# Nine modulations of a two-layer diffusion block leave the mixing of layer 0 for four other places

## The chip, the cores and the metric

One core of a Trainium2 chip runs the kernel. The metric is the device time of one execution in microseconds (us). The engines are PE (TensorE), DVE (VectorE), ACT (ScalarE), POOL (GpSimd) and SP (SyncE, which here only issues DMA); each runs its own program in order and waits on semaphores. All data are float32.

## The reference

256 context tokens and 256 latent tokens of width 1024 go through two layers. What matters here:

```
shift, scale, gate = adaLN(SiLU(c))       # 6 vectors of 1024 for each layer, for latents (c) and context (c_ctx)
h = rms_norm(x) * (1 + scale1) + shift1
y = concat(retention(h), gqa(h), hgrn2(h), differential(h)) @ w_out     # one input projection feeds all four
x = x + gate1 * y
h = rms_norm(x) * (1 + scale2) + shift2
x = x + gate2 * moe(h)                    # 32 experts, best group, top 2 inside it
out = rms_norm(x)                         # latents only
```

The last layer needs the context only as keys and values: its queries, its output projection and its experts are computed for the 256 latents.

## The kernel before

**Data.** `xT` and `hT` hold the tokens feature-major, 8 tiles of 128 features by 512 tokens (context first). Weights are streamed in units of 1 MB. Dense weights pass through `ring`, six units; a dense load (one modulation, one chunk of the input projection, half of the output projection) is two units. So a load can be issued once the third load ahead of it in the order `DENSE[L]` (lines 170 to 182) has been read by PE: `release_unit` (L511) waits for the PSUM bank of its last reader, then `load_dense` (L487) issues the DMA on SP, in order.

**Modulations.** The six vectors of a layer are computed as 12 modulations (lm, u) of 512 columns: u 0 and 1 are the shift, 2 and 3 the scale, 4 and 5 the gate of the first half of the layer, 6 to 11 those of the second. `modulation` (L604) is 8 float32 matmuls into one bank, which the profile shows as 16; ACT copies the bank to `mod_rows` (`mod_copy`, L1021; two buffers, so copy m waits for the turn of m - 2); `mod_turn` (L615) turns it feature-major with 4 float32 matmuls (8 in the profile); DVE adds the bias (`mod_add`, L1395). Four are computed at the start, the other 20 (`MOD_LATER`, L55: eight of layer 0 and twelve of layer 1) beside the mixing of layer 0.

**Order.** One list, `plan_jobs` (L231), gives the order in which PE fills the eight PSUM banks, job n in bank n modulo 8; each engine's program follows it. Layer by layer: sums of squares (`ss1`), POOL's inverse root, its spread over partitions by PE (`ss1b`), normalisation on DVE and modulation on ACT, the first eight projections, then 20 levels of the HGRN2 scan (`hl`, slots 0 to 19), retention (slots 20 to 23), grouped-query attention (GQA, slots from 24 on, a step each, one softmax row tile a step), differential attention (`df`, from `df_slot`), the output projection (`outp`, `out`), second norm (`ss2`, `ss2b`), routing (`router`, `h2t`, `pos`, `idx`), experts. Each slot carries side work: projections, modulations, rotary, head norms (`side_items`, L134). A modulation of slot s has its copy in slot s + 1 and its turn in slot s + 2.

**Experts.** Tokens are sorted into blocks of 64 rows, one expert each; up to 48 blocks in layer 0 and 40 in layer 1, and 32 are used in each (16 on each of two buffers). Even blocks use the six units of `ring`, odd ones six spare units laid over other tiles. Every engine loops over all pairs of blocks and skips the unused ones; PE and SP do it with Else branches that count the semaphores `used` and `landed` up (L969 to L972, L563 to L570), so that the counts are known when the next layer goes on. ACT writes the rows y to DRAM (L1205), waits for the last stores after its loop and tells POOL (L1214 to L1216), which then gathers two rows for each token (L1346). ACT scales the second, DVE weighs (L1913), PE turns (L979), DVE adds to `xT` (L1928). SP waits for all gathers (L531) before it loads the dense weights of layer 1.

**Expert loads ahead of the table.** Experts 0 and 1 always have a block, so their weights are asked for before routing is done: expert 0 (ring) as the output projection frees units, expert 1 (spare) when the mixing is over (L551 to L553).

## Time and profile before

| | us |
|---|---|
| median of 3 runs | 2064.92 (2064.88 to 2069.6) |
| profiled execution | 2062.75 |
| its span, first to last instruction | 2061.0 |
| PE busy in the span | 1646.5 (80%) |
| DVE, ACT, POOL busy | 535.5, 406.4, 204.4 |
| bytes moved | 538.4 MB, mean 261 GB/s |

How to read it: busy times add up an engine's instructions; matmuls overlap a little, and their ends are modelled. A row of the timeline gives the start, the busy time and the engine, the line of kernel.py (of helpers often: L597 is `mm`), the operation with output and inputs, a count where several are merged, and in brackets the idle time of the engine ahead of it with what ended it. SPq, ACTq, DVEq, PEq and POOLq are the engines' sequencers. The granted clock (PEclk) is 1.00 at 2.4 GHz and 0.50 at 1.2 GHz.

### The profile page before, as it was taken

The page shows a single profiled execution, that of the slowest core. Times are in us where ns is not written, and L with a number is a line of the kernel's source. Part 1 is how long each engine was busy: PE and PEld are TensorE (multiplying, and loading weights), DVE is VectorE, ACT ScalarE, POOL GpSimd, SP SyncE. Part 2 cuts the span into 40 slices and gives each one's busy share as a digit, 9 for nine tenths or more (in the row PEclk, how much of TensorE's full clock was granted, in tenths as well). Part 3 has the DMA queues.
Part 4 walks back from the last instruction along what each step waited for, and adds up shares of the span by engine and source line. Part 5 has one row for each costly group of instructions (what it writes and reads, how often), then busy time and mean ns, then how long its engine had stood idle before and what let it go on. Part 6 is the DMA issues. An engine that isn't in the chain of part 4 may idle for free. (4 is left out here: it accounts for less than half of the span.)

```text
span 2061.0 us, 28611 instructions
## 1 busy us (share of the span) xinstructions
PE 1646.5 (80%) x9586; PEld 891.3 (43%) x9586; DVE 535.5 (26%) x1317; ACT 406.4 (20%) x698; POOL 204.4 (10%) x265
## 2 busy tenths in 40 slices
PE   5999998899858777777774779888859877787774
PEld 3445554444534433333332545554545433333332
DVE  3153732264341011000001233533541101000012
ACT  2231242152211101010111231152321011011011
POOL 2043301000000000000001013200000000000001
PEclk8999997899879999999997799988879999999997
DMA  9823322490449999999995221111149999999993
GB/s 377 287 80 125 127 110 91 163 358 10 190 161 404 409 413 408 409 410 407 403 414 208 103 82 42 74 49 41 62 176 405 416 413 419 417 407 413 416 419 130
DMA packets 86301, 538.40 MB, mean 261 GB/s; under 512 B 12152, under 2 KB 13240, under 8 KB 26208
## 3 DMA queue, kind: packets, MB, share of 16 engines
q1 hardware_dynamic: 69312, 494.44, 59.1%
q0 software_dynamic: 9936, 30.57, 4.5%
q10 hardware_dynamic: 6992, 12.62, 1.6%
q8 instruction: 34, 0.56, 0.1%
q14 instruction: 27, 0.22, 0.0%
HBM read 511.33 MB, written 26.25 MB: 261 GB/s over the span
## 5 line engine op out<-in xcount | busy, mean ns | idle before, releaser
L597 PE MATMUL bank<-ring,featT 128*64 128x256 f32 (+1 forms) x2560 | 370.6, 436 | 97.7 <-DMA ring<-in_w_expert 69.2
L597 PEld LDWEIGHTS bank<-ring,featT 128*64 128x64 f32 x2560 | 176.5, 140 | 280.9 <-DMA ring<-in_w_expert 126.4
L597 PE MATMUL bank<-featT 128*64 128x512 f32 (+5 forms) x1248 | 252.3, 503 | 46.3 <-DVE featT L1907 23.5
L597 PE MATMUL bank<-hT,ring 128*128 128x512 f32 (+1 forms) x672 | 269.6, 560 | 18.6 <-ACT hT L1014 18.6
L1902 DVE TENSOR_TENSOR featT<-featT,bank 128x256 f32<-128x256 f32 x64 | 26.9, 421 | 858.6 <-PE bank L597 845.5
L597 PEld LDWEIGHTS bank<-hT,ring 128*128 128x128 f32 x672 | 133.3, 202 | 143.6 <-issue 127.6
L597 PEld LDWEIGHTS bank<-featT 128*64 128x64 f32 (+2 forms) x1248 | 100.3, 148 | 164.1 <-issue 73.6
L597 PE MATMUL bank<-ring,hT 128*128 128x512 f32 (+1 forms) x256 | 103.7, 559 | 0.0
L597 PE MATMUL bank<-scratch,featT 128*64 128x256 f32 x512 | 63.4, 391 | 39.4 <-DMA scratch<-in_w_expert 38.3
L597 PE MATMUL bank<-featT,ring 128*128 128x512 f32 (+1 forms) x256 | 91.6, 505 | 4.0 <-ACTq L1104 2.2
L1257 POOL TENSOR_TENSOR inv_rms<-mean_sq,minus_half 128x8 f32<-128x8 f32 x22 | 36.0, 1652 | 549.7 <-DVEq L1381 549.7
L1196 ACT ACTIVATE scratch<-bank 128x512 f32<-128x512 f32 x32 | 19.1, 597 | 344.6 <-PE bank L597 344.6
L1196 ACT ACTIVATE featT<-bank 128x512 f32<-128x512 f32 x32 | 19.1, 597 | 306.3 <-PE bank L597 306.3
L993 ACT ACTIVATE featT<-bank 128x512 f32<-128x512 f32 (+3 forms) x50 | 27.0, 540 | 246.9 <-PE bank L597 245.4
L597 PE MATMUL bank<-mats,sq 128*128 128x1 f32 (+1 forms) x376 | 56.3, 275 | 23.4 <-DMA norm<-in_norm 10.8
L1193 ACT ACT_TABLE_LOAD x32 | 41.1, 1283 | 160.9 <-PE bank L597 160.9
L597 PE MATMUL bank<-Wst,featT 128*64 128x256 f32 x512 | 62.0, 384 | 12.9 <-DMA Wst<-in_w_expert 11.9
L1100 ACT ACTIVATE scratch<-bank,stat 128x512 f32<-128x512 f32 (+1 forms) x72 | 44.4, 616 | 134.9 <-DVE stat L1539 131.0
L597 PEld LDWEIGHTS bank<-mats,sq 128*128 128x128 f32 x376 | 55.8, 228 | 34.5 <-ACT sq L1072 11.0
L597 PEld LDWEIGHTS bank<-ring,hT 128*128 128x128 f32 x256 | 48.6, 195 | 45.7 <-issue 29.2
L597 PE MATMUL bank<-Wst,vtok 128*64 128x256 f32 x320 | 49.4, 467 | 22.6 <-DVEq L1701 11.0
L1340 POOL DMA_INDIRECT scratch<-h,idx_now x30 | 27.3, 911 | 388.6 <-issue 388.6
(242 smaller groups left out, 1700.8 us busy)
## 6 DMA issues: line engine op xcount, KB each, us to landing
ring<-in_w_expert SPq DMA_DIRECT2D x192, 1024.0 KB, 28.2
featT<-in_w_expert SPq DMA_DIRECT2D x96, 1024.0 KB, 28.6
ring<-in_w_mod SPq DMA_DIRECT2D x48, 1024.0 KB, 8.4
vtok<-in_w_expert SPq DMA_DIRECT2D x32, 1024.0 KB, 27.1
Wst<-in_w_expert SPq DMA_DIRECT2D x32, 1024.0 KB, 27.9
scratch<-in_w_expert SPq DMA_DIRECT2D x32, 1024.0 KB, 28.1
ring<-in_w_in SPq DMA_DIRECT2D x28, 1024.0 KB, 6.8
y_rows<-zeros POOLq DMA_DIRECT2D x1, 12288.0 KB, 48.9
```

The source lines that it names most:

```text
L597: return pe.matmul(out, lhsT, rhs, start=start, stop=stop, skip_group_check=True, **kw)
L993: st.did(act.activation(out, in_, func, **kw), done)
L1100: st.did(act.activation(prob[:, made % 3, m, 0:keys], bank(key)[:, 0:keys], ACT.Exp, bias=stat[:, s4, 1:2], scale=d ** -0.5, accum_out=sta ...
L1193: act.activation(sg, banks[2][:, 0:256], ACT.Silu).then_inc(sem("sg", L), 1)
L1196: act.activation(ysb[odd], banks[5][:, :], ACT.Copy).then_inc(sem("y_read", L), 1)
L1257: did(pool.tensor_tensor(inv_rms[:, n % 4, :, :], mean_sq[:, n % 4, :, :], minus_half[:, :, :], ALU.pow), sem("inv_rms"))
L1340: pool.indirect_dma_start(xg[odd][0:usual, :], None, d["h2"], bass.IndirectOffsetOnAxis(idx_now[0:usual, odd:odd + 1], 0)).then_inc(sem("g ...
L1902: dve.tensor_tensor(hm, sg, banks[3][:, 0:256], ALU.mult).then_inc(sem("hm", L), 1)
```

## The change

Of the 20 later modulations, 11 stay beside the mixing of layer 0 (`MOD_SIDE`), one slot of each four or so. Three (`MOD_LAST`, layer 1's u 3 to 5) go behind the output projection of layer 0: one between `ss2` and `ss2b`, two behind `h2t`, with turns behind `ss2b` and `pos`. Six (`MOD_AFTER`, layer 1's u 6 to 11) go into the beginning of layer 1's dense order: three behind the experts of layer 0, while the rows are gathered, one between `ss1` and `ss1b`, two behind `ss1b`, with turns behind `ss1b` and behind the first and the second projection. With them: the semaphores `landed`, `used` and `spare_landed` exist once for each layer, so the Else branches of PE and SP go; the first six units of layer 1 are issued as the last block of layer 0 gives each unit free, ahead of the wait for the gathers; expert 0's loads in layer 0 come behind expert 1's, for its ring units now hold `MOD_LAST`; POOL and not ACT waits for the y stores. Other semaphores are merged across layers and uses, with the same order of work.

```diff
+MOD_AFTER = MOD_LATER[14:]
+MOD_SIDE, MOD_LAST = MOD_LATER[:11], MOD_LATER[11:14]
...
-        mods = [4, 5, 10, 11, 17, 18, 23] + [GQA_SLOT + x for x in (0, 4, 6, 8, 10, 12, 14, 16)] + [df + x for x in (0, 1, 3, 5, 6)]
+        mods = [4, 10, 17, 23] + [GQA_SLOT + x for x in (4, 8, 12, 15)] + [df + x for x in (1, 3, 5)]
...
-    order = [("mod", 0, u) for u in range(MOD_FIRST)] if L == 0 else []
+    order = [("mod", *lu) for lu in ([(0, u) for u in range(MOD_FIRST)] if L == 0 else MOD_AFTER)]
...
-    return order + [("out", L, i) for i in range(2)]
+    order += [("out", L, i) for i in range(2)]
+    return order + ([("mod", *lu) for lu in MOD_LAST] if L == 0 else [])
...
+LAST_MODS = {
+    "out": [("mod", 0)], "ss2b": [("modT", 0)], "h2t": [("mod", 1), ("mod", 2)], "pos": [("modT", 1), ("modT", 2)]}
+AFTER_MODS = {
+    "experts": [("mod", 0), ("mod", 1), ("modT", 0), ("mod", 2), ("modT", 1), ("modT", 2)],
+    "ss1": [("mod", 3)], "ss1b": [("modT", 3), ("mod", 4), ("mod", 5)],
+    "first": [("modT", 4)], "second": [("modT", 5)]}
...
 SP
-                elif n >= RING:
-                    sp.wait_ge(used[n % RING], n // RING + spare_loads[L])
+                elif L:
+                    sp.wait_ge(used_in[L - 1][n % RING], blocks + ring_loads[L - 1])
...
                 if L:
+                    load_dense(sp, L, 0, RING, n)
                     sp.wait_ge(sem("y_all_gathered"), 1)
-                load_dense(sp, L, RING if L == 0 else 0, 2 * len(DENSE[L]))
+                load_dense(sp, L, RING, 2 * len(DENSE[L]))
...
-                load_expert(0, 0, None)
+                if L:
+                    load_expert(0, 0, None)
                 sp.wait_ge(sem("mix_read"), L + 1)
                 load_expert(1, 1, None)
+                if L == 0:
+                    load_expert(0, 0, None)
...
 PE
+                if L == 0:
+                    pe.wait_ge(sem("y_read", L), n + 1)
+                    modulate_columns(mods_after("experts"))
...
 ACT
+                else:
+                    for lu in MOD_AFTER[3:4]:
+                        mod_copy(*lu)
                 modulate(L, 0, [0, 1], sem("h_ready"))
+                if L:
+                    for lu in MOD_AFTER[4:6]:
+                        mod_copy(*lu)
...
-                act.wait_ge(sem("y_stored", L, 0), ((n + 1) >> 1) * 32 + 32)
-                act.wait_ge(sem("y_stored", L, 1), (n >> 1) * 32 + 32)
-                act.sem_inc(sem("y_all"), 1)
+                if L == 0:
+                    for lu in MOD_AFTER[:3]:
+                        mod_copy(*lu)
...
 POOL
-                pool.wait_ge(sem("y_all"), L * PER_LAYER["y_all"] + 1)
+                pool.wait_ge(sem("y_stored", L, 0), ((n + 1) >> 1) * 32 + 32)
+                pool.wait_ge(sem("y_stored", L, 1), (n >> 1) * 32 + 32)
+                pool.sem_inc(sem("gather_turn"), 1)
...
 DVE
                 normalized((L, "ss1b"), 0, sem("h_ready"), L * PER_LAYER["h_ready"])
+                if L:
+                    for lu in MOD_AFTER[3:6]:
+                        mod_add(*lu)
...
+                if L == 0:
+                    for lu in MOD_AFTER[:3]:
+                        mod_add(*lu)
                 weigh(0)
                 weigh(1)
```

## Rows read from the trace of the kernel before

**Rows 1.** The page, activity in 40 slices of 51.5 us.

```profile
PE   5999998899858777777774779888859877787774
PEclk8999997899879999999997799988879999999997
DMA  9823322490449999999995221111149999999993
```

**Rows 2.** Busy us (instructions) of PE, PEld, DVE, ACT, POOL; clock, DMA share, GB/s.

```profile
346.00:409.70 63.70, 55.10 (x249) 27.38 (x248) 18.18 (x49) 11.81 (x26) 3.27 (x2) 0.79 0.32 132
409.70:429.80 20.10, 18.13 (x130) 8.96 (x128) 9.03 (x31) 9.96 (x23) 0.00 (x0) 1.00 0.76 298
432.50:463.20 30.70, 29.64 (x198) 14.87 (x196) 24.78 (x83) 19.91 (x53) 0.00 (x0) 0.92 0.92 364
1106.00:1130.00 24.00, 0.20 (x2) 0.00 (x0) 3.85 (x3) 5.99 (x6) 7.73 (x8) 0.59 0.52 182
```

**Rows 3.** Timeline of PE, layer 0: a modulation and a turn.

```profile
251.93 1.92 PE L597 MATMUL bank<-ring,ccs 128*32 128x512 f32 x16
280.20 0.95 PE L597 MATMUL bank<-mod_sel,mod_rows 128*128 128x2 f32 x8
```

**Rows 4.** Timeline of PE and DVE at slots 5, 11 and 18.

```profile
156.44 1.16 PE L597 MATMUL bank<-scratch 64*128 64x128 f32 x16 [1.19 <-DVEq L1634]
...
209.52 0.84 DVE L1627 TENSOR_TENSOR scratch<-scratch,featT 128x256 f32<-128x256 f32 x1
211.30 1.16 PE L597 MATMUL bank<-scratch 64*128 64x128 f32 x16
...
257.93 2.00 PE L597 MATMUL bank<-scratch 64*128 64x256 f32 x16 [1.13 <-DVEq L1634]
```

**Rows 5.** Timeline of SP and PE around the wait for a modulation's weights.

```profile
388.13 52.20 SPq L497 DMA_DIRECT2D ring<-in_w_mod  x20
...
395.40 3.64 PE L597 MATMUL bank<-ring,ccs 128*32 128x512 f32 x16 [4.78 <-DMA ring<-in_w_mod]
398.97 2.07 PE L597 MATMUL bank<-featT 64*128 64x512 f32 x2
402.87 4.96 PE L597 MATMUL bank<-Wst,vtok 128*64 128x256 f32 x24 [0.78 <-ACT Wst L993]
...
408.39 1.12 PE L597 MATMUL bank<-featT 64*128 64x512 f32 x2
429.79 2.81 PE L597 MATMUL bank<-Wst,vtok 128*64 128x256 f32 x24 [0.78 <-ACT Wst L993]
```

**Rows 6.** Timeline of PE (a turn) and DVE (its one wait in the differential steps).

```profile
336.09 1.84 PE L597 MATMUL bank<-mod_sel,mod_rows 128*128 128x2 f32 x8
...
441.66 0.17 DVE L1398 TENSOR_TENSOR modT<-bank,b_mod 128x8 f32<-128x8 f32 x1 [1.09 <-PE bank L597]
```

**Rows 7.** Timeline of PE, layer 0: out products' end, spread of the second norm, pos.

```profile
549.41 3.00 PE L597 MATMUL bank<-mats,sq 128*128 128x1 f32 x24
...
554.75 2.05 PE L597 MATMUL bank<-mats,inv_rms 128*128 128x128 f32 x8 [2.34 <-POOL inv_rms L1257]
...
577.36 1.87 PE L597 MATMUL bank<-mask,mats 128*128 128x160 f32 x10 [3.97 <-DVEq L1767]
```

**Rows 8.** Windows (columns as rows 2), then timeline and chain behind the experts.

```profile
1095.00:1100.00 5.00, 3.55 (x32) 1.89 (x30) 0.00 (x0) 0.38 (x1) 0.00 (x0) 1.00 0.61 254
1110.00:1115.00 5.00, 0.00 (x0) 0.00 (x0) 0.00 (x0) 1.03 (x1) 0.82 (x1) 0.54 0.00 0
...
1107.96 0.99 ACTq L1205 DMA_DIRECT2D y_rows<-scratch  x2
1114.18 0.96 POOL L1346 DMA_INDIRECT featT<-y_rows,rows_of_token  x1 [55.58 <-ACTq L1216]
1130.08 5.74 PE L979 MATMUL bank<-mats,featT 128*128 128x128 f32 x32 [23.88 <-PEq L972]
1130.58 1.28 DVE L1913 SCALAR_TENSOR_TENSOR featT<-featT,gk 128x1024 f32<-128x1024 f32 x1 [1.17 <-ACT featT L1220]
...
2029.65 0.02 ACTq L1216
```

**Rows 9.** Timeline of PE and ACT, first norm and first projections of layer 1.

```profile
1150.26 2.04 PE L597 MATMUL bank<-mats,inv_rms 128*128 128x128 f32 x8 [2.66 <-POOL inv_rms L1257]
1161.16 43.44 PE L597 MATMUL bank<-hT,ring 128*128 128x256 f32 x128 [8.86 <-ACT hT L1014]
1166.81 0.38 ACT L993 ACTIVATE featT<-bank 128x256 f32<-128x256 f32 x1 [5.70 <-PE bank L597]
1170.27 0.38 ACT L993 ACTIVATE featT<-bank 128x256 f32<-128x256 f32 x1 [3.07 <-PE bank L597]
```

More of the change, by code:

```diff
@@ L76 @@
     qk_arg=18, qk_exp=18, dec=16, dec_free=8, mix_read=1, x_mixed=8,
-    mask=1, idx=1, table=1, scores=1, scores_T=1, y_all=1,
+    mask=1, idx=1, table=1, scores=1, scores_T=1,
     x_done=8, one_hots=1, normed=6)
@@ L160, in side_items @@
         slots[GQA_SLOT + 3 + x].append(("osb", x))
-    for slot, lu in zip(mods, MOD_LATER):
+    assert L or len(mods) == len(MOD_SIDE)
+    for slot, lu in zip(mods, MOD_SIDE):
         slots[slot].append(("mod", *lu))
@@ L198, in softmax_pair, with pairs_ahead, norm_number @@
     return n // len(tts), tts[n % len(tts)]
+def pairs_ahead(L):
+    return sum(HEADS * len(token_tiles(x)) for x in range(L))
+def norm_number(name, L):
+    return 2 * L + (name == "ss2")
 def side_jobs(L, slot):
@@ L228, in softmax_jobs, with last_mods, mods_after, mod_jobs @@
     return jobs
+LAST_MODS = {
[4 more added lines that the diff above has]
+    "first": [("modT", 4)], "second": [("modT", 5)]}
+def last_mods(L, stage):
+    return [(what, *MOD_LAST[n]) for what, n in LAST_MODS[stage]] if L == 0 else []
+def mods_after(stage):
+    return [(what, *MOD_AFTER[n]) for what, n in AFTER_MODS[stage] if n < len(MOD_AFTER)]
+def mod_jobs(items):
+    return [(lm, what, u) for what, lm, u in items]
 def plan_jobs():
@@ L241, in plan_jobs @@
         else:
-            jobs.append((L, "ss1b"))
-        jobs += [(L, *x) for x in PROJ_FIRST + PROJ_LEAD]
+            jobs += [(L, "ss1b")] + mod_jobs(mods_after("ss1b"))
+        for n, x in enumerate(PROJ_FIRST + PROJ_LEAD):
+            jobs.append((L, *x))
+            if L and n < 2:
+                jobs += mod_jobs(mods_after(("first", "second")[n]))
         for m in range(LEVEL_STEPS):
@@ L701, in project @@
                     end(ins, (L, *item))
-                for item in PROJ_FIRST + PROJ_LEAD:
+                for n, item in enumerate(PROJ_FIRST + PROJ_LEAD):
                     project(item)
+                    if L and n < 2:
+                        modulate_columns(mods_after(("first", "second")[n]))
                 def rotate(f):
@@ L965, in _ @@
                 with pe.Fori(0, nb // 2) as pair:
[L966 to L972 removed]
+                    with pe.If(pair * 2 < n):
+                        experts_block(pair, 0)
+                        with pe.If(pair * 2 + 1 < n):
+                            experts_block(pair, 1)
+                if L == 0:
+                    pe.wait_ge(sem("y_read", L), n + 1)
+                    modulate_columns(mods_after("experts"))
                 for n, g in enumerate(segs):
```

134 lines of the change are left out of this document (75 added, 59 removed).

## The prediction

> **What bounds the kernel now.** I read the page first (activity in 40 slices), then the busy time by stage, then the order of PE's instructions around each modulation, then its waits. In the slices [rows 1] the span falls into four parts: two stretches in which DMA is at 9 tenths and some 410 GB/s (the experts of layer 0 and of layer 1), and ahead of each a stretch in which PE is at 7 to 9 tenths and DMA mostly low. The expert stretches are bound by their weights: 32 blocks of 6 MB in each layer. Nothing in the change alters their bytes, so their length stays. The mixing of layer 0 is PE's: in the three windows of its softmax part PE is busy 55.1 of 63.7, 18.1 of 20.1 and 29.6 of 30.7 us [rows 2], so PE work taken out there can shorten the path, as far as another engine is not as full. DVE is nearly that in the third window (24.8 of 30.7, without counting gaps between its instructions). Between the two layers lie 24.0 us in which PE does 0.2 us of work [rows 2]: room to put work into.
>
> **What the change does to PE's queue.** Of 20 later modulations nine leave the mixing of layer 0: three go into the second norm and routing of layer 0, three behind its experts, three into the first norm and projections of layer 1. One modulation is 16 matmuls in 1.92 us and one turn (modT) 8 in 0.95 us [rows 3], at the full clock: 2.87 us; at the half clock 3.64 [rows 5] and some 1.84 [rows 6]. Nine are 25.8 us of full-clock PE work. What each gives back depends on what is late next; the slots by the old numbering:
>
> 1. Scan levels, slots 5, 11, 18. Behind slot 5's modulation the next level still waited 1.19 us, and behind slot 18's 1.13 us, both for DVE's level factors [rows 4]: there the 1.92 us only lengthen a wait, worth 0. Behind slot 11's the level at 211.30 did not wait; DVE's last factor before it began at 209.52 and took 0.84 us, so it was ready at 210.36 and 0.94 us come back. The three turns stand beside projections, where PE is the late one: 3 x 0.95. Sum 3.8 us (bounds 2.9, and 8.6 if none is covered).
> 2. First softmax slots. The modulation of GQA's slot 0 and its turn: 1.92 + 1.84 (at the half clock, [rows 6]); of slot 6: 1.92 + about 1.0. ACT and DVE are far from full here (11.8 and 18.2 of 63.7 us, [rows 2]). 6.7 us (bounds 3, 6.7).
> 3. A stall goes. The modulation of GQA's slot 8 waited 4.78 us for its weights: SP could issue them only at 388.13, when the last projection out of the ring's slot was over [rows 5]. In the new order the third dense load ahead of slot 8's modulation is the one of slot 23, read long before, and the next modulation (slot 12) has the projection's slot with some 20 us to spare; going through the whole new order by that rule I find no load released late. So the 4.78 us go. With them goes what follows: PE ran at the half clock up to 407.8; modulation, two scores and the weighted values took 3.64 + 2.07 + 4.96 us, where the same at the full clock takes 1.92 + 1.12 + 2.81 [rows 3, 5], 4.8 us, and the transposes between them 0.5. Together 10.1; since softmax's own chain can show in place of the stall I take 9 (bounds 4.8, 10.1).
> 4. GQA's tail (slots 10 to 16: four modulations and four turns become two and two). PE loses 2 x 2.87, about 5.8 us of 20.1. ACT is busy 10.0 and DVE 9.0 us in this window [rows 2], in a chain scores, maximum, exponential, scaling, turn that goes round the engines, so not all comes back: 4 us (bounds 0, 5.8).
> 5. Differential attention, first eight steps: slots 0 and 6 lose theirs, 5.7 us of PE. DVE sat idle once for 1.09 us [rows 6] and saves two additions of 0.17 us with their gaps; it is then full. 2 us (bounds 0, 5.7).
>
> Mixing of layer 0: 3.8 + 6.7 + 9 + 4 + 2 = 25.5 us.
>
> **Where the nine land.**
> 6. Second norm and routing of layer 0. The first sits between the sum of squares and its spread, where PE waited 2.34 us for POOL's inverse root; its weights come early. At the full clock 1.92 us fit. Two sit ahead of "pos", where PE waited 3.97 us for DVE's mask, and 3.84 us fit [rows 7]. The turns wait for ACT's copies; PE's next work is then 9 us away. The additions on DVE lie in its waits for PE. Experts 0's weights, asked for at 455 to 550 before, now follow expert 1's and the reading of the last three modulations, about 554 to 578; the first block began at 599.5, after they land. 0 us (cost 4.6 if all three run at the half clock, 3.64 each; gain 1 if the work keeps the clock up for the spread, which took 2.05 us).
> 7. Behind the experts. PE's Else branches over the 16 unused blocks (48 slots, 32 used) go: PE stood 23.88 us there [rows 8]. That wait itself was covered: DVE's last weighing began at 1130.58 and took 1.28, so no addition could start before 1131.86. The gain is in the store's wait: ACT issued the last y rows from 1107.96 for 0.99 us, ran through its 8 unused pairs, and POOL's first gather began only at 1114.18 [rows 8]. POOL now waits for the stores itself, its unused pairs long behind it. In layer 1 ACT had 4 unused pairs, and its wait had ended 0.7 us ahead of 2029.65 with stores issued some 2.5 us before that [rows 8], so a store lands in at most 2.4 us or so: POOL starts near 1111.3, 2.9 us earlier, and the whole chain of gathers, weighings and additions with it. Against it: PE's three modulations start when its own 8 unused pairs are through (ACT's took some 5 us for 8, so about 1110.8); at the half clock for the first two, then full, with turns: until about 1123.6. DVE adds them, then weighs four times by about 1.3: 1129.3, where the gathers alone would let it end at 1128.9 and before it ended at 1131.86. Gain 2.5 us (bounds: a loss of 1 with all at the half clock, 2.9). The six loads are asked for as the last block frees each unit, 1093 to 1106, when DMA is at 0.61 and falling to nothing [rows 8].
> 8. First norm of layer 1. One modulation in POOL's 2.66 us wait (PE is at the half clock there: the spread took 2.04): 3.64 costs 1.0 us. Turn, modulation, modulation lie in the 8.86 us before the first projection [rows 9]. ACT copies one ahead of its modulate work, on time, and two behind it, ahead of the first evacuation, which is not yet due. Two turns between the projections cost 1.9 us. Their own ring slots delay the projections' weights to about 1149, due at 1159: covered by 3 us. PE comes to the projections warm; the first two took 5.65 and 3.46 us by ACT's copies behind them at 1166.81 and 1170.27 [rows 9], so 2.2 come back. Net cost 0.7 us (bounds: cost 5, gain 2).
> 9. The end: POOL waits for itself, at most 0.9 us; 0.5 us.
>
> Sum: 25.5 + 0 + 2.5 - 0.7 + 0.5 = 27.8 us. The profiled execution took 2062.75 us (span 2061.0, 1.75 around it), 2.2 below the median; its sum gives 2035, and from the median of 2064.92 I forecast **2037 us**.
>
> **Rivals.**
> - *The chains bind.* PE gives its time back as waits on DVE and ACT, and the slow stretch stays. For it: the two level waits and DVE's 24.8 of 30.7 us. Against: no other PE wait over 2 us in the windows but the stall. Terms then 3.8 + 3.3 + 4.8 + 0 + 0, and 2.3 from the rest: 14 us, 2051.
> - *Nothing is covered.* Terms 1 to 5 at their upper bounds, 36.9, and 2.9 + 0.9 - 0.7: 40 us, 2025. The level waits speak against it.
> - *Contention at the handover.* 6 MB of weights run beside the last store and 4 MB of gathers; 10 MB at some 410 GB/s are 24 us, and from 1104 that ends at 1128.6, in balance; were the weights served first, the gathers would end some 10 us later than they now would. 2047. DMA at 0.61 and less from 1095 on speaks against it. The Trainium skill (Trainium Kernel Development and Optimization, Key Constraints) says that transfers of all issuing queues run on the same 16 engines and interleave; by that, this is the rule to fear, and it gives the 1128.6 above, since an interleaving shares the delay out.
> - *Slower: the clock.* With less work between softmax steps PE waits more and is granted 1.2 GHz instead of 2.4. The stretch after the stall shows it: 0.79 in that window, 1.00 in the next with its four modulations [rows 2]. Each microsecond of full-clock work that turns slow costs one, so it decides from 28 us on; the full-clock work of windows two and three without the modulations is some 36 us, and with 10 before them 46: 2064.9 - 27.8 + 46 = 2083. Against: the work between steps stays over 80% of each step, and the longest new wait is near 1 us. The Trainium skill (TensorE: Matmul & The Clock Gate, HAM oscillation) warns of just this, idle gaps that throw the array back to the half rate, each to be warmed up again; the trace agrees on the stall, and by that rule terms 4 and 5 would turn into costs.
>
> **How the numbers follow.** Forecast 0.62, chains 0.17, nothing covered 0.10, contention 0.06, clock 0.05. The range 2027 to 2051 holds the first, the second up to its value, contention, and a fifth of the third. No change is anything within 0.3% (6.2 us) of 2064.92. The first four are faster by more, less a tail of the second: 0.91; 0.04 same; 0.05 slower.
>
> **What would show it.** The last out product's end in layer 0 (549.4 before, [rows 7]) should come near 524: that is terms 1 to 5, and beyond 538 the chains win. No DMA wait on PE in 350 to 470. Experts of layer 0 start 25 us earlier and are as long. From the last expert matmul to the first projection of layer 1, 55 us before, about 53. Layer 1's mixing as before. I am wrong if PE's clock in the differential steps falls to 0.7 or less, or if the first block waits for weights.

## The result: 2051.3 us, half of the gain that was forecast

The changed kernel takes 2051.27 us (median of 4 runs, 2050.66 to 2055.23) against 2064.9 for the kernel before (4 runs beside it, 2060.9 to 2069.6): ratio 0.9939, 95% interval 0.9921 to 0.9958. That is 13.6 us faster; 27.8 were forecast, and the range ended at 2051, a quarter of a microsecond below what was measured. The profiled execution took 2050.86 us with a span of 2049.1, which is 11.9 less than the span of before. The direction was right; the size was not.

The page of the changed kernel, in 40 slices as in [rows 1]:

```profile
PE   6989998989878777777776979888859877777784
PEclk9999997889979999999997889998879999999996
DMA  9821211441679999999998411211159999999993
```

The expert stretches look as they did. DMA's burst in the ninth slice has become a 4 (it was a 9), and in the two slices ahead of the first expert stretch it reads 6 and 7 instead of 4 and 4. The clock's low slices, the seventh and eighth (309 to 412 us), are as low as they were, though the stall is gone, and the ninth reads 8 for 9.

To see where the time went, take the start of the modulation in scan slot 4 as the zero (149.11 us before, 146.22 after). Up to there the two kernels do the same work, and the difference is not the change's: five kernels with one and the same code up to that point (the changed one and four of the experiments) reach it at 145.6, 146.2, 147.9, 149.9 and 150.3 us. So 2.9 of the 11.9 us are the start's, and 9.0 are to be explained:

| stretch | before | after | gain | forecast |
|---|---|---|---|---|
| slot 4's modulation to the projection behind slot 18 | 110.74 | 110.98 | -0.2 | 3.8 (step 1) |
| on to the stall's place (first softmax slots) | | | 2.6 | 6.7 (step 2) |
| the stall and what follows | | | 11.1 | 9 (step 3) |
| GQA's tail | | | 2.2 | 4 (step 4) |
| differential steps, to the out products' end | 119.62 | 119.62 | 0.0 | 2 (step 5) |
| second norm and routing, to the first rows turned for the experts | 48.17 | 48.16 | 0 | 0 (step 6) |
| experts of layer 0 | 510.38 | 511.38 | -1.0 | 0 |
| last y store's issue to the first gather | 6.22 | 7.89 | -1.7 | 2.5 (step 7) |
| first gather to the first projection, and on to the third | 46.98 | 50.79 | -3.8, then -1.5 | -0.7 (step 8) |
| layer 1 from there | | | 1.4 | 0.5 (step 9) |

The third of step 1's three turns (0.95 us) stands behind slot 18's projection, so by place step 1's row has 2.8 us of the forecast and step 2's 7.7.

**The stall is gone.** Timeline of PE in the changed kernel around the place of [rows 5] (start us, duration, engine, line, operation, out<-in, idle time before it):

```profile
374.03 8.73 PE L637 MATMUL bank<-hT,ring 128*128 128x512 f32 x16
384.33 1.92 PE L637 MATMUL bank<-ring,ccs 128*32 128x512 f32 x16
388.67 2.81 PE L637 MATMUL bank<-Wst,vtok 128*64 128x256 f32 x24 [0.78 <-ACT Wst L1050]
398.41 3.64 PE L637 MATMUL bank<-ring,ccs 128*32 128x512 f32 x16
```

No wait for a DMA is left, the modulation takes 1.92 instead of 3.64 us and the weighted values 2.81 instead of 4.96: step 3 as it was worked out. But the projection ahead takes 8.73 us, where the last one before took 7.03, and the next modulation 3.64: the slow stretch has not gone from the kernel, it has moved in pieces to where work was taken out.

**The scan.** First before, then after, the stretch around slot 5, whose modulation left:

```profile
153.33 1.92 PE L597 MATMUL bank<-ring,ccs 128*32 128x512 f32 x16
157.53 7.13 PE L597 MATMUL bank<-hT,ring 128*128 128x512 f32 x16
```

```profile
153.53 2.08 PE L637 MATMUL bank<-scratch 64*128 64x128 f32 x16 [3.02 <-DVEq L1709]
155.54 9.20 PE L637 MATMUL bank<-hT,ring 128*128 128x512 f32 x16
164.57 0.95 PE L637 MATMUL bank<-mod_sel,mod_rows 128*128 128x2 f32 x8
```

The wait for DVE's factors grew from 1.19 to 3.02 us, as step 1 said: the modulation had been free. What it did not say is in the next two figures: the level takes 2.08 instead of 1.16, and the projection 9.20 instead of 7.13. From slot 4's modulation to the turn behind that projection are 18.35 us, 15.39 before. Taking 1.92 us of work out made this stretch 3.0 us longer.

**Behind the experts.** Timeline of the changed kernel, to be laid beside [rows 8, 9]:

```profile
1075.57 13.45 SPq L538 DMA_DIRECT2D ring<-in_w_mod  x6
1090.45 0.98 ACTq L1274 DMA_DIRECT2D y_rows<-scratch  x2
1093.06 3.64 PE L637 MATMUL bank<-ring,ccs 128*32 128x512 f32 x16 [4.41 <-issue]
1098.34 0.96 POOL L1417 DMA_INDIRECT featT<-y_rows,rows_of_token  x1 [57.54 <-DMA y_rows<-scratch]
1101.98 3.51 PE L637 MATMUL bank<-ring,ccs 128*32 128x512 f32 x16 [1.41 <-DMA ring<-in_w_mod]
1110.92 3.65 PE L1036 MATMUL bank<-mats,featT 128*128 128x128 f32 x16 [3.54 <-DVE featT L1993]
1116.42 3.65 PE L1036 MATMUL bank<-mats,featT 128*128 128x128 f32 x16 [1.84 <-DVE featT L1993]
1149.13 5.41 PE L637 MATMUL bank<-hT,ring 128*128 128x256 f32 x16 [4.51 <-ACT hT L1071]
```

POOL now waits for the store itself, as forecast, and waits longer: 7.89 us from the store's issue, where ACT's detour had taken 6.22. The six loads of layer 1 were asked for between 1075.6 and 1089.0 us, ahead of that store; PE waited for the last of them until 1101.98, 3.6 us after the first gather. The 32 transposes of y run in two groups of 16 with 1.84 us between them instead of one group of 32, and from the start of the sum of squares to the first projection are 27.51 us, 23.95 before.

### The profile page after: what moved, and what is told of

It is laid out like the page before. It is cut to its first block and busy times, and to the rows that moved or that the text cites. A ratio compares the mean times of both kernels' runs of the same rounds, so it can differ in the third digit from the quotient of the medians.

```text
span 2049.1 us, 28068 instructions
## 1 busy us (share of the span) xinstructions
PE 1659.7 (81%) x9586; PEld 898.4 (44%) x9586; DVE 535.4 (26%) x1317; ACT 406.5 (20%) x698; POOL 204.6 (10%) x265
## 5 line engine op out<-in xcount | busy, mean ns | idle before, releaser
L637 PE MATMUL bank<-scratch,featT 128*64 128x256 f32 x512 | 62.5, 386 | 39.5 <-DMA scratch<-in_w_expert 39.5
L637 PE MATMUL bank<-mats,sq 128*128 128x1 f32 (+1 forms) x376 | 64.5, 298 | 23.2 <-DMA norm<-in_norm 11.2
L637 PEld LDWEIGHTS bank<-mats,sq 128*128 128x128 f32 x376 | 64.2, 260 | 34.3 <-DMA norm<-in_norm 11.2
L637 PE MATMUL bank<-scratch 64*128 64x128 f32 (+1 forms) x496 | 47.3, 329 | 27.8 <-DVEq L1709 27.8
## 6 DMA issues: line engine op xcount, KB each, us to landing
Wst<-in_w_expert SPq DMA_DIRECT2D x32, 1024.0 KB, 27.8
```

The costliest lines, as they stand in the source:

```text
L637: return pe.matmul(out, lhsT, rhs, start=start, stop=stop, skip_group_check=True, **kw)
```

## The experiments

Each of twelve kernels was timed in five rounds beside the kernel before, four to a batch: 2066.1 us for it in the first, 2064.3 in the second, 2063.2 in the third. The table has the stages of each kernel's trace in us: (a) slot 4's modulation to the positions' matmuls of the routing, (b) from there to the first rows that PE turns for the experts, (c) last y store's issue of layer 0 to the first gather, (d) on to layer 1's first sum of squares, (e) on to its first projection.

| kernel | a | b | c | d | e | median | ratio, 95% interval |
|---|---|---|---|---|---|---|---|
| before | 428.25 | 20.22 | 6.22 | 23.03 | 23.95 | | |
| after | 409.82 | 23.03 | 7.89 | 23.28 | 27.51 | 2051.3 | 0.9939, 0.9921 to 0.9958 |
| x1_stall | 419.77 | 20.77 | 6.22 | 23.56 | 26.49 | 2055.7 | 0.9955, 0.9936 to 0.9974 |
| x2_side14 | 409.51 | 21.56 | 7.87 | 23.10 | 27.02 | 2050.4 | 0.9929, 0.9901 to 0.9956 |
| x3_store_first | 411.27 | 22.64 | 3.35 | 40.24 | 27.17 | 2065.7 | 0.9996, 0.9977 to 1.0015 |
| x4_burst | 410.95 | 21.69 | 7.78 | 24.34 | 24.03 | 2050.7 | 0.9933, 0.991 to 0.9956 |
| x5_fill | 407.57 | 20.58 | 8.10 | 23.40 | 25.61 | 2047.6 | 0.9927, 0.9902 to 0.9952 |
| x6_side17 | 424.79 | 20.66 | 7.96 | 23.35 | 25.79 | 2057.7 | 0.9968, 0.9952 to 0.9984 |
| x7_idxturn | 410.88 | 22.87 | 7.91 | 24.61 | 25.61 | 2050.9 | 0.9946, 0.9923 to 0.9969 |
| x8_all | 424.61 | 22.81 | 3.35 | 36.40 | 23.06 | 2069.5 | 1.0029, 1.0012 to 1.0046 |
| x9_turns | 409.74 | 22.14 | 7.79 | 23.52 | 27.35 | 2051.7 | 0.995, 0.9932 to 0.9969 |
| x10_best | 409.93 | 20.86 | 7.93 | 24.65 | 24.03 | 2047.0 | 0.9923, 0.9894 to 0.9953 |
| x11_side14 | 409.57 | 22.72 | 7.80 | 24.94 | 24.49 | 2045.2 | 0.9926, 0.9898 to 0.9954 |
| x12_late | 422.38 | 20.12 | 3.28 | 22.67 | 26.59 | 2052.2 | 0.9955, 0.993 to 0.998 |

Column (a) tells how far one trace can be trusted: after, x3, x4, x7 and x9 have the same code there and read 409.7 to 411.3. Column (b) of after, x2, x3, x4 and x5, the same code too, reads 20.6 to 23.0.

**x1_stall: the stall alone.** The kernel before; the modulations of GQA's slots 8 and 10 are taken from slots 10 and 11.

```diff
-... [GQA_SLOT + x for x in (0, 4, 6, 8, 10, 12, 14, 16)] ...
+... [GQA_SLOT + x for x in (0, 4, 6, 10, 11, 12, 14, 16)] ...
```

> The kernel before with one edit: the modulation of GQA's slot 8 moves to slot 11 and that of slot 10 stays, so that no weights of a modulation are late; all 20 stay in the mixing. Theory 1 (most of what the change gained in the mixing is this stall and the half clock behind it, 11.1 us between the profiles): the DMA wait of 4.78 us is gone, the weighted values behind it take 2.8 instead of 5.0 us, about 10 us faster than before, 2055. Rival (the gain is the PE work that left): under 5 us faster, 2060 to 2065.

Measured: 10.5 us below the kernel before in its batch, and 8.5 us earlier at the routing's positions with all twenty modulations still in place. So the stall alone gives most of what the change gains in time, and 8.5 of its 18.4 us in (a); moving nine modulations elsewhere brings the other 9.9 us there and loses a good part of them again further on. The intervals of x1_stall and of the changed kernel overlap, so their times alone do not tell them apart.

**x2_side14: three modulations back in the scan.** The changed kernel; the three of layer 1's norm return to slots 5, 11 and 18 (the three of the routing and the three behind the experts stay where the change put them).

```diff
-MOD_AFTER = MOD_LATER[14:]
-MOD_SIDE, MOD_LAST = MOD_LATER[:11], MOD_LATER[11:14]
+MOD_AFTER = MOD_LATER[17:]
+MOD_SIDE, MOD_LAST = MOD_LATER[:14], MOD_LATER[14:17]
...
-        mods = [4, 10, 17, 23] + ...
+        mods = [4, 5, 10, 11, 17, 18, 23] + ...
```

> The kernel after with three modulations put back into the mixing of layer 0, at scan slots 5, 11 and 18; three stay behind the experts, none are left in the first norm of layer 1. Theory 1 (in the scan levels DVE's factors set the pace, so taking a modulation out there only makes PE wait and lose its clock): the mixing takes the same time within 1 us, and the beginning of layer 1 gets back what the three cost it (3.6 us between the last addition and the third projection, in part the clock): 2 to 5 us faster than after, 2046 to 2049. Rival (each modulation is PE time on the path): the mixing 3 x 2.87 = 8.6 us longer, the kernel 3 to 6 us slower than after, 2054 to 2057.

Measured: (a) is 409.51, not longer than after's 409.82, with 8.6 us more PE work in it (three modulations and three turns, [rows 3]); the time is 2050.4. What step 1 sold for 3.8 us is worth nothing. That three modulations fit in at no cost pointed to the clock, and x5_fill tests that.

**x5_fill: work that nobody needs.** The changed kernel, with 16 matmuls of a modulation's shape in slots 5, 18, 24 (GQA's 0) and 30 (GQA's 6), the places that the change emptied. Nobody reads their result.

```diff
+        for slot in (5, 18, 24, 30):
+            slots[slot].append(("fill", slot))
...
+                            for half in range(2):
+                                for q in range(4):
+                                    ins = mm(ps[32 * q:32 * q + 32, :], ccs[:, 4 * half + q, :], hT[:, 4 * half + q, :],
+                                             half == 0, half == 1, tile_position=(0, 32 * q))
```

> The kernel after with PE work that computes nothing used (a modulation's 16 matmuls, on other data, with no weights loaded, no copy and no turn) at four places in layer 0 from which the change had taken a modulation: scan slots 5 and 18, GQA slots 0 and 6. Theory 1 (PE waits for DVE there anyway, and its longer waits bring the half clock to what follows): in the scan the added 1.92 us lie in the wait (3.0 and 3.3 us become 1.2), and the projection behind slot 5 takes 7.1 us instead of 9.2: the stretch from slot 4 to slot 7 is 2 us shorter although it holds more work; in the softmax slots each costs at most its 1.9 us. The kernel as fast as after or up to 4 us faster. Rival (PE work on the path): 4 x 1.92 = 7.7 us slower.

Measured: with 7.7 us more work (four times 1.92) the routing is reached 2.2 us earlier than after, and the time is 2047.6. PE at slot 5 in x5_fill:

```profile
150.87 1.92 PE L640 MATMUL bank<-hT,ccs 128*32 128x512 f32 x16
153.98 1.16 PE L640 MATMUL bank<-scratch 64*128 64x128 f32 x16 [1.19 <-DVEq L1721]
```

The wait is back at 1.19 and the level at 1.16, to the hundredth the figures of [rows 4], and the turn behind the next projection comes 15.40 us after slot 4's modulation. The windows of the scan and of the first softmax slots (busy us of PE with its instructions, PEld, DVE, ACT, POOL; granted clock, DMA share, GB/s), first after, then x5_fill:

```profile
146.20:316.00 169.80, 154.65 (x774) 87.27 (x772) 84.07 (x171) 46.93 (x58) 38.90 (x51) 0.95 0.26 100
316.00:388.70 72.70, 65.49 (x257) 33.10 (x257) 20.55 (x59) 16.38 (x38) 6.55 (x4) 0.81 0.07 26
```

```profile
146.60:314.70 168.10, 156.59 (x822) 86.13 (x820) 85.30 (x174) 48.55 (x62) 39.08 (x51) 0.97 0.26 101
314.70:386.00 71.30, 64.06 (x272) 32.95 (x271) 19.74 (x55) 14.81 (x33) 6.55 (x4) 0.86 0.07 26
```

In the second line of each pair PE has 15 recorded matmuls more in x5_fill and 1.4 us less busy time; the clock is 0.86 instead of 0.81. The fourteen traces together show at which slots this repeats, whatever else their kernels do:

| place | work in the slot | slot empty |
|---|---|---|
| slot 5: the projection behind it | 7.13 us in nine traces | 7.76 to 9.29 in five |
| slot 18: the level and the projection behind it | 2.00 and 7.13 in nine | 2.60 to 3.44 and 7.34 to 8.18 in five |
| GQA's slot 6: the projection behind it | 7.03 in five | 8.73 in nine |

That is the cause at these three places: in a slot where PE waits, a modulation is not only free, it pays for the clock of what follows. At GQA's slot 0 nothing of the kind shows: the projection at 333.82 took 8.72 us in the changed kernel, and 8.49 before, with a modulation in the slot.

x10_best has the same mixing code as x5_fill. It repeats the scan (107.13 us from slot 4's modulation to the projection behind slot 18; x5_fill 107.14, the five kernels without work in slots 5 and 18 110.9 to 111.0) but not the softmax slots, where its clock is 0.82 and the gain is lost again; its (a) is 409.93:

```profile
313.90:388.30 74.40, 67.21 (x271) 34.27 (x270) 19.75 (x55) 14.80 (x33) 6.55 (x4) 0.82 0.07 25
```

So over the whole mixing the fills bring between 0 and 3 us; that 7.7 us of work cost nothing is seen twice.

**x6_side17: six of the nine back in the mixing.** None is left behind the experts or in the norm.

```diff
-        mods = [4, 10, 17, 23] + [GQA_SLOT + x for x in (4, 8, 12, 15)] + ...
+        mods = [4, 5, 10, 11, 17, 18, 23] + [GQA_SLOT + x for x in (0, 4, 8, 10, 12, 14, 16)] + ...
```

> The kernel after with all six modulations of MOD_AFTER put back into the mixing (17 there, 3 in the second norm and routing): none behind the experts, none in the first norm. The order of loads has no late one. Theory 1: the mixing is 2 to 5 us longer than after (two of them stand in GQA's tail, where a modulation cost 1.1 us, one in GQA's slot 0), the handover and the first norm are 5 to 8 us shorter: 2 to 5 us faster than after. Rival (the six were well placed): the mixing 6 x 2.87 = 17 us longer, the kernel some 8 us slower than after.

Measured: 2057.7, 6.4 us slower than after (the two intervals just touch); this expectation failed. The handover and the first norm gave 1.6 us to the first projection, 1.2 of it in the sum of squares, but (a) is 15 us longer: 5.5 in GQA's tail, 5.6 in the differential steps, 2.5 ahead of the tail and 2.0 in the second norm, less 0.6 elsewhere. The windows of GQA's tail and of the first differential steps, after and then x6_side17:

```profile
388.70:411.30 22.60, 20.17 (x110) 9.66 (x110) 10.05 (x32) 9.96 (x23) 0.00 (x0) 0.85 0.79 313
411.30:445.20 33.90, 30.10 (x172) 15.36 (x172) 24.40 (x81) 18.71 (x51) 0.00 (x0) 0.82 0.60 234
```

```profile
391.60:419.70 28.10, 26.13 (x158) 12.31 (x158) 10.49 (x34) 10.55 (x24) 0.00 (x0) 0.88 0.96 389
419.70:459.20 39.50, 38.34 (x172) 18.11 (x173) 24.69 (x81) 19.30 (x52) 0.00 (x0) 0.62 0.54 211
```

In the tail the two modulations and two turns (48 matmuls) cost 5.5 us: they have nothing to hide behind, and that part of step 4 was right. In the differential steps the two kernels run the same modulations, 172 matmuls each, and PE is busy for 30.1 us in one and 38.3 in the other: clock 0.82 and 0.62. In the kernel before the same steps with five modulations, 220 matmuls, took 32.3 us at 0.93:

```profile
429.80:463.20 33.40, 32.34 (x220) 16.78 (x220) 24.78 (x83) 20.50 (x54) 0.00 (x0) 0.93 0.92 367
```

33.4, 33.9 and 39.5 us for five, three and three modulations: here the clock outweighs the work. It is not chance: x8_all and x12_late, with x6_side17's mixing, repeat the stretch (39.6 us, clock 0.62), and the nine kernels with the changed kernel's tail take 33.9 to 34.0 at 0.81 or 0.82. In x6_side17 the last two modulations of the tail already ran slowly, 3.60 and 3.13 us. So what stands in the tail decides the clock of the steps behind it; which part of it does, with the same three modulations and four turns in the stretch, no run here settles.

**x3_store_first: is it the transfers?** The changed kernel; SP asks for the six units of layer 1 only when the y rows are stored.

```diff
+                    sp.wait_ge(sem("y_landed"), 1)
                     load_dense(sp, L, 0, RING, n)
...
+                if L == 0:
+                    pool.sem_inc(sem("y_landed"), 1)
```

> The kernel after; SP issues the six units for the modulations behind the experts only when the last y rows are stored. Theory 1 (the last y store took 6.9 us to land because it shares the DMA engines with these six loads): the first gather starts within 3 us of the store's issue instead of 6.9. The three modulations behind the experts then wait for their weights, landing beside 4 MB of gathers, and DVE's weighing comes later: 3 to 10 us slower than after in total. Rival (a store behind the experts takes 7 us whatever runs beside it): the first gather stays where it is.

Measured: store to gather 3.35 us instead of 7.89, so the six units beside it cost the store 4.5 us. The time is 2065.7 all the same, because now the gathers run beside the loads from their start. SP, POOL and PE in x3_store_first:

```profile
1098.46 3.09 SPq L538 DMA_DIRECT2D ring<-in_w_mod  x6
1099.16 0.96 POOL L1420 DMA_INDIRECT featT<-y_rows,rows_of_token  x1 [53.13 <-DMA y_rows<-scratch]
1106.97 3.32 PE L638 MATMUL bank<-ring,ccs 128*32 128x512 f32 x16 [12.97 <-DMA ring<-in_w_mod]
1131.80 6.28 PE L1037 MATMUL bank<-mats,featT 128*128 128x128 f32 x32 [3.07 <-DVE featT L1996]
```

The first transpose comes 32.6 us after the first gather, 12.6 in the changed kernel. The rows of DMA issues (size, count, median us from issue to landing), x3_store_first over 1086 to 1125 us, and after over the same window:

```profile
featT<-y_rows,rows_of_token POOLq DMA_INDIRECT x8, 17.3
```

```profile
featT<-y_rows,rows_of_token POOLq DMA_INDIRECT x8, 6.1
```

**x4_burst: one group of transposes.** The changed kernel; PE waits for all four weighed tiles before it transposes.

```diff
-                        pe.wait_ge(sem("y_tok"), 4 * L + 2 * n + 2)
+                        pe.wait_ge(sem("y_tok"), 4 if L == 0 else 4 * L + 2 * n + 2)
```

> The kernel after; PE starts turning the y rows of layer 0 only when all four token tiles are weighed, so that its 32 transposes come in one piece, as they did before. Theory 1 (the sum of squares took 13.8 instead of 10.4 us because PE had waited between two short bursts and went into it at the half clock): the sum of squares takes about 10.4 us again, less 1 us for the later start: 2 us faster than after. Rival (the clock does not depend on how the transposes are packed): sum of squares 13.8 us, up to 1 us slower.

Measured: the 32 transposes take 5.30 us instead of twice 3.65, and the sum of squares behind them, the same 64 matmuls, 10.63 instead of 13.79:

```profile
1117.47 5.30 PE L1036 MATMUL bank<-mats,featT 128*128 128x128 f32 x32 [8.59 <-DVE featT L1993]
1124.04 10.63 PE L637 MATMUL bank<-mats,sq 128*128 128x1 f32 x64 [1.26 <-ACT sq L1063]
```

The windows of that sum, the changed kernel and then x4_burst, differ in the clock, 0.50 and 0.67 (0.69 in the kernel before):

```profile
1121.62:1135.40 13.78, 13.78 (x68) 13.77 (x72) 2.90 (x6) 4.26 (x7) 0.00 (x0) 0.50 0.63 263
1124.04:1134.60 10.56, 10.56 (x65) 10.54 (x65) 2.90 (x6) 4.26 (x7) 0.00 (x0) 0.67 0.68 286
```

From the start of the sum to the first projection are 24.03 us, 23.95 in the kernel before, with three modulations in between that the kernel before did not have. All fourteen traces tell the two apart: from the end of the sum to the first projection are 13.2 us in the five kernels without modulations in the norm (x2, x6, x8, x11, x12), 13.6 in before and x1_stall, and 13.4 to 13.7 with three, but for x3_store_first (14.4). So the modulations in the norm cost under 0.6 us up to the projection, and 3.4 of the 3.6 us by which (e) grew were the clock's in the sum of squares; the late start takes 1.1 back. How far the grouping sets that clock is less sure than one pair makes it look: the sum took 9.8 to 12.9 us in the seven traces with one group of transposes and 11.9 to 13.8 in the seven with two. The whole kernel is 2050.7, no measurable change.

**x7_idxturn and x9_turns: the routing.** In the changed kernel the turns of the last two modulations waited for ACT and came in front of the indices' matmuls, and (b) was 2.8 us longer than before. x7_idxturn puts them behind those matmuls on PE, with their additions on DVE behind the indices' cast; x9_turns moves the additions behind the index columns as well.

```diff
-        jobs += ... + [(L, "pos")] + mod_jobs(last_mods(L, "pos")) + [(L, "idx")]
+        jobs += ... + [(L, "pos"), (L, "idx")] + mod_jobs(last_mods(L, "pos"))
```

> The kernel after; in layer 0's routing PE turns the last two modulations behind the index matmuls instead of ahead of them, and DVE adds them after it has copied the indices. Theory 1 (ACT's copies were late, since its h stores take 7 us beside the experts' weights, and PE's index matmuls stood behind the turns): from pos to the first row transpose 20.2 us as before the change instead of 23.0, all later 2.5 us earlier. Rival (the stores themselves, or the gathers, are late): no change there.

> The kernel after, with the PE turns of the last two modulations behind the indices' matmuls and VectorE's two additions moved behind the copies of the index columns and the table of experts (in x7_idxturn they stood in front of those copies, which came 4.4 us after the indices' cast instead of 1.4). Theory that the routing's loss is these two turns alone (3.54 us at half clock, first on TensorE's way to the indices, then on VectorE's): from the positions' matmuls to the first row transpose 20.2 us as before instead of 23.0, first block at about 576.3, time 2.7 below after (2048). Rival, that a transfer or ScalarE is late next: again 22.9, time as after.

Measured: in both the indices' matmuls come 10.40 us after the positions' instead of 13.63. In x7_idxturn the gain was spent on DVE, whose two additions held up the index columns by 3 us: an edit that moved the cost and did not test it. In x9_turns the columns are in time and POOL's first gather is not; first x9_turns (ACT's last store of h, the columns, the gather), then the kernel before:

```profile
567.72 0.33 ACTq L1239 DMA_DIRECT2D h<-scratch  x1
573.67 0.21 DVE L1932 COPY idx_now<-idx 64x1 int32<-64x1 int32 x2 [1.20 <-issue]
578.11 1.04 POOL L1409 DMA_INDIRECT featT<-h,idx_now  x1 [39.37 <-issue]
```

```profile
578.41 0.33 ACTq L1173 DMA_DIRECT2D h<-scratch  x1
591.98 0.20 DVE L1855 COPY idx_now<-idx 64x1 int32<-64x1 int32 x2 [1.20 <-issue]
593.97 1.04 POOL L1340 DMA_INDIRECT featT<-h,idx_now  x1 [39.36 <-issue]
```

Before, the gather follows the columns by 1.99 us; in x9_turns by 4.44, and it follows the last store of h by 10.4 us (x11_side14: 10.5, x10_best: 11.3). In after, x2, x3, x4, x5 and x9 alike the gather follows the last store by 10.33 to 10.39 us, wherever the turns stand, and that store is issued 6.4 to 9.0 us after the positions' matmuls, 1.05 in the kernel before; (b) goes up and down with it. The rival held: the turns and the stores of h were late by almost the same, and the stores alone are enough. The row of DMA issues says why the stores are late, before and then after:

```profile
h<-featT ACTq DMA_DIRECT2D x3, 512.0 KB, 2.6
```

```profile
h<-featT ACTq DMA_DIRECT2D x3, 512.0 KB, 8.7
```

In the changed kernel expert 1's weights are asked for from 531.6 us on, two units of expert 0's behind them and its last four at 554.1, since the last modulations use the ring until then; the stores are issued between 551.2 and 565.0. In the kernel before, all of these loads were asked for by 553.2, and the first store only at 572.5. The windows of the stores (columns as above), before and after: DMA share 0.52 and 1.01.

```profile
572.00:582.00 10.00, 3.26 (x23) 2.92 (x21) 6.91 (x28) 3.98 (x7) 0.00 (x0) 0.80 0.52 210
```

```profile
551.00:567.00 16.00, 6.78 (x56) 3.85 (x55) 12.21 (x48) 4.87 (x9) 0.00 (x0) 0.75 1.01 400
```

**x8_all: everything that seemed to help.** x6_side17 with the edits of x4, x7 and x3 together.

> The kernel after with 17 modulations in the mixing, as the run with 17 alone, and three more edits: the turns behind the index matmuls, the y rows of layer 0 turned in one piece, and the first six units of layer 1 issued when the y rows are stored. Theory 1 (each of the four costs found is real and they add up): 2.5 us from the turns, 4.5 from the store, 2 to 3 from the sum of squares at the full clock, and 2 to 5 from the modulations: 10 to 14 us faster than after, 2037 to 2041. Rival (the costs stand beside one another and only the longest counts): under 6 us faster.

Measured: 2069.5, slower than the kernel before; this failed by far. Column (d) says where: the burst and the late turns did what they did alone ((e) is 23.06), but from the first gather to the sum of squares are 36.4 us. The loads stood beside the gathers, as in x3_store_first, whose loss I had put on its modulations' waiting for weights. Here no modulation waits, and it is lost again: the eight gathers of layer 0 landed after 17.3 us in the median, 6.3 in the kernel before. That reading led to x12_late.

**x12_late: loads behind the gathers.** x6_side17, with the wait for the gathers ahead of the first six units, as in the kernel before.

```diff
+                    sp.wait_ge(sem("y_all_gathered"), 1)
                     load_dense(sp, L, 0, RING, n)
-                    sp.wait_ge(sem("y_all_gathered"), 1)
```

> As x6_side17 (17 modulations in the mixing, none behind the experts or in the norm), but the six units of layer 1 are issued only after the y rows are gathered, as in the kernel before. Theory that transfers beside the y rows' store and gathers slow them: store issue to first gather 3.4 instead of 8.0, gathers landing in 5.8, first y transposes 19 us after the last store issue (x6_side17 21.5, x8_all 33.2), time 2 to 3 below x6_side17's 2057.7 (2055). If the store and the gathers are slow for another reason than the shared transfers: 8 us and no gain. If the units then land too late for the first projection: a wait on in_w_in ahead of it and a time above x6_side17.

Measured: 2052.2, 5.5 below x6_side17, but in another batch: the ratios are 0.9955 and 0.9968 with overlapping intervals, so the times do not show the gain. The trace does, in its place: (c) and (d) together are 25.95 us, 31.31 in x6_side17. In x12_late:

```profile
1101.76 0.99 ACTq L1274 DMA_DIRECT2D y_rows<-scratch  x2
1105.04 0.96 POOL L1417 DMA_INDIRECT featT<-y_rows,rows_of_token  x1 [52.80 <-DMA y_rows<-scratch]
1117.88 3.63 PE L1036 MATMUL bank<-mats,featT 128*128 128x128 f32 x16 [17.88 <-DVE featT L1993]
1120.05 2.98 SPq L538 DMA_DIRECT2D ring<-in_w_in  x6
```

The store lands in 3.28 us and the first transpose follows it by 16.1, 21.5 in x6_side17 (I had said 19), 22.1 in the kernel before. The units land in time: nothing waits for them. From the last store to the first projection are 52.5 us, the shortest in the table (53.2 before, 58.7 after). So step 7's first half, POOL waiting for the store itself, is worth 2.9 us as forecast, when nothing runs beside the store.

**x10_best and x11_side14: do the gains add up?** x10_best is the changed kernel with the fills, the burst and the late turns. x11_side14 has real modulations in slots 5, 11 and 18 in their place, fills in 24 and 30, and none in the norm.

> After, with three edits that touch different stages: dummy matmuls in slots 5, 18, 24 and 30 (x5_fill: 2.7 earlier at the out products' end), the later turns of x9_turns (2.8), and layer 1's y transposes in one burst (x4_burst: 3 in the sum of squares). If the gains add up, 8 us below after in the first layer's and the norm's milestones and a time of 2042 to 2044. If each is taken back by the next wait (ScalarE's hT, the expert weights, the gathers): 2047 to 2050.

> As x10_best, but slots 5, 11 and 18 hold real modulations again (the three that the norm of layer 1 has in after), with dummy matmuls only in slots 24 and 30. The norm of layer 1 then holds no modulation: its first projection comes 23 rather than 28 us after the sum of squares starts. Theory (modulations in the scan's slots are free, in the norm they cost 3 to 5): 3 to 5 us below x10_best, 2038 to 2041. Rival, that what the norm holds is covered by waits there: as x10_best.

Measured: 2047.0 and 2045.2, ratios 0.9923 and 0.9926. Both are 4 to 6 us below after, short of the 7 to 9 and 10 to 13 expected, and the intervals overlap with after's, so neither is shown to be better. By column, the burst's 3.5 us in (e) stay and cost 1.4 in (d); of the fills' gain in (a) the scan's part appeared and was lost in the softmax slots. The two stand alike in (e), 24.03 with three modulations in the norm and 24.49 with none: the rival held, the norm's waits cover them.

## Why the prediction was wrong, step by step

Two things stood in the sum at nothing that were not nothing: the clock behind each wait that the change lengthens (steps 1, 2, 5 and 8), and the transfers beside the last store (step 7, which even has the wrong sign).

*Step 1 (scan, 3.8): failed.* "There the 1.92 us only lengthen a wait, worth 0" was right for slots 5 and 18, and too kind: the longer wait let the clock fall, and the next projection took 9.20 instead of 7.13 us. The turns' time (1.9 us in this stretch, the third turn lies behind it) and slot 11's 0.94 were gained and lost again. Measured -0.2; with slots 5 and 18 filled, 3.6 (107.14 us from slot 4's modulation to the projection behind slot 18, against 110.74).

*Step 2 (6.7): mis-sized, 2.6 measured.* The work was not covered by a wait, but its going cost clock: the projection at 374.03 us took 8.73 us where it had taken 7.03, and the one behind slot 18 7.87 instead of 7.13. The rest of the difference is in pieces of about half a microsecond or less, a slower score and longer waits, and no run takes them apart.

*Step 3 (9): the mechanism was right, 11.1 measured*, one above its upper bound of 10.1; the stall alone (x1_stall) gave 8.0 at the out products' end.

*Step 4 (4): mis-sized, 2.2 measured*, a new wait of 1.40 us for ACT and a modulation at 3.64. *Step 5 (2): 0.0*: in the first eight steps PE did 48 matmuls less in 2.2 us less of busy time (30.10 against 32.34), so the clock took 3.5 of the 5.7 us. The windows show the rest too: PE waited 3.8 us of the stretch, 1.1 before, so the other 2.2 and half a microsecond more went into waits, as the chains' rival said; no run tested on which engine. The out products ended at 530.91, where 524 was forecast and 538 marked the chains' rival; less the start's 2.9 it is 15.6 us gained of 25.5.

*Step 6 (0): right in the sum, by two terms that were not in it*: 2.8 us gained ahead of the positions (spread and modulations ran at the full clock), 2.8 lost behind them, since the last store of h, beside the first experts' weights, was issued 7.9 us later.

*Step 7 (2.5): failed, sign and all: -1.7.* Its bound for the store, 2.4 us, came from layer 1's end, where no load runs. Beside the six units the store took 6.9 us from the end of its issue. The price of the contention rival, 10 us, was too high for this kernel, because the six units were asked for as the last blocks freed them and were nearly through when the gathers began (6.1 us each); x3_store_first and x8_all, which moved them into the gathers, paid 13 to 17 in (d). "DMA at 0.61 and less from 1095 on" was read from a trace in which the six loads were not there.

*Step 8 (-0.7): mis-sized, -5.3.* The modulations were covered in the norm as said. The clock in the sum of squares was not in the step: the transposes of y came in two short groups at 3.65 us each, and the 64 matmuls behind them took 13.8 us instead of 10.4. The 10.4 is itself no constant: x1_stall, with one group and the code of the kernel before, has 12.9.

*Step 9 (0.5): 1.4 between the third projection and the end*, inside what two traces of one code differ by.

*The rivals.* The chains' rival named 2051, what was measured, with 0.17. Its number was right and its route was not: it kept the slow stretch of the stall (4.8; 11.1 measured) and left the handover with a gain. The clock rival had the mechanism behind much of what is missing, and I had made it all or nothing, 46 us from the stall on, with 0.05. It came as 2 us here and 3 there: slot 5, slot 18, GQA's slot 6, the differential steps, the sum of squares. The Trainium skill (TensorE: Matmul & The Clock Gate, HAM oscillation) describes, for groups of matmuls between waits for DMA, the half rate as coming back in each gap and being paid again in each group; the traces agree, here for waits on VectorE: 9.20 us for a projection behind a wait of 3.02 us and 7.13 behind one of 1.19, and it should have been weighed as a price on each wait that the change lengthens. On the handover, the Trainium skill (DMA: Bandwidth & Descriptors, Queues, rings and completion order) says that each of the 16 engines takes turns between the queues that have work for it, a packet at a time. By that a small store shares the engines with large loads instead of having them alone; the runs agree, 3.3 us from issue to gather alone, 7.9 beside six loads of 1 MB.

## What to carry to other kernels

Work taken out of a place where the matrix engine waits is worth nothing, and can cost more than itself (1.92 us out, 3.0 us longer at slot 5), since the wait grows by as much and the next long group can run at the lower clock: price every lengthened wait with the matmuls behind it, at both speeds. When a transfer is moved earlier, list what small transfer on a critical path it will now lie beside, and take that one's duration from a stretch of the trace with loads running, not from a quiet one; the order store, gathers, then loads was the fastest here from the last store to the first projection. Read a single trace from a common milestone, since the start alone differed by up to 4.7 us between kernels with the same code.

## What the runs showed of the hardware that I had not expected

- Sixteen matmuls without a purpose (1.92 us each time) in four slots left the kernel as fast or faster. The granted clock of the scan went from 0.95 to 0.97 and 0.98 in the two kernels that had them; that of the first softmax slots from 0.81 to 0.86 in one, and to 0.82 in the other.
- The same 172 matmuls took 30.1 us of PE's time in one kernel and 38.3 in another (clock 0.82 and 0.62), in nine traces with the one mixing and three with the other. What in the code ahead of them decides it is open.
- A gather of 512 KB lands in 6.3 us alone (median of layer 0's eight in the kernel before), 6.1 when six loads of 1 MB are nearly through, and 17.3 when they are asked for with it. A 512 KB store of h lands in 2.6 us alone, and in 8.7 beside expert weights.
